# Decay exponents in half-chunk products and inverse roots as GpSimd powers in a hybrid encoder block

## The chip, the cores and the metric

One Trainium2 chip, eight NeuronCores, one sequence of 4096 tokens per core; nothing is exchanged between the cores. The metric is device time in microseconds of the slowest core.

## The reference, cut to what matters

One layer: x plus a gated mixer, then plus a gated mixture of experts, with adaptive RMSNorms; the mixer is half gMLP, half a bidirectional Mamba-2 scan in chunks of 128 tokens with 16 heads. What the change touches is the decay inside a chunk and every inverse root:

```python
def rmsnorm(x, g):
    y = xf * lax.rsqrt(jnp.mean(xf * xf, axis=-1, keepdims=True) + EPS)
def ssd_chunked(x, dt, a, bm, cm):          # per direction
    a_cs = jnp.cumsum(da, axis=-1)
    lower = jnp.tril(jnp.ones((SSD_CHUNK, SSD_CHUNK), dtype=bool))
    seg = a_cs[..., :, None] - a_cs[..., None, :]
    decay_in = jnp.exp(jnp.where(lower, seg, -jnp.inf))
    y_diag = jnp.einsum('bcgls,bcgrls,bcsgrp->bclgrp', scores, decay_in, xr)
```

The backward direction is the same on the flipped sequence, so its decay matrix is the upper triangle; both meet on the diagonal. The roots are those of both adaptive norms, of gMLP's LayerNorm and RMSNorm, of the scan's gated norm (two groups) and of the final norm.

## The kernel before, in words

The program is built as a list of operations with their reads and writes. A planner, `Prog._place` (L182), orders the queue of every engine: at each step it takes the operation that can start first by planned durations, ties by program order, within a window of operations and with PSUM banks given by class (L554). `flush` (L304) emits the queues and semaphores. Each engine then runs its queue in that order. DMAs are issued from SP's queue, indirect ones and the weight conversions from GpSimd's (POOL).

There are 32 chunks of 128 tokens and 8 tiles of 512. The profile falls into start-up and four stretches:

- **Stage A** (about 97 to 822 us) goes through the tiles backwards. `front` (L674) loads and normalises x, transposes it to hT; `proj` (L717, matmul L724, eviction L727) computes the scan's input channels; `dt_tile` (L741) computes time steps and their cumulative sums, splits them into three bf16 terms, transposes them, copies g (log of dt less the cumulative sum) to gT (L819) and stores the sums to cs_s (L821); `conv` (L824, matmul L831) follows, then four times `chunk` (L838).
- In `chunk` the decay exponent of head h at (s, l) is g[s,h] + cs[l,h]. Per group of four heads and per direction, one matmul makes it: lhsT is gT (48 rows of g's terms and three rows of ones), rhs is RR (48 rows that select a head, three rows that hold cs, loaded per chunk from cs_s). A second matmul adds the direction's mask by the identity (L883), and ACT takes the exp (L885) into Ef or Eb: 16 matmuls and 8 exps of 512 columns per chunk. DVE then, per half of the heads, adds Eb to Ef (L892) and multiplies by the scores scT (L894). The y products follow (L915, L918), then the store y_s.
- **Stage B** (822 to 1990 us) goes through the chunks forwards: `zpart`, `gmlp`, `ssd`, `outp`, and every fourth chunk `router`, which ends in eight indirect scatters tok_s (L1349) on POOL. Each chunk takes four roots with `rpow` (L1141): at L1169 and L1186 (gMLP), L1238 (scan, two columns, ahead of yb L1240) and L1261 (second norm). y_s is read back as yv (waited for at L1233).
- Stage C (1990 to 2440 us) runs the experts on gathered tiles; the tail gathers their outputs (L1574), adds, takes eight four-column roots (L1584) and stores.

The root, `rsqrt` (L428), is two Newton steps from an integer guess: six DVE instructions for one column (L433, L435, L449, L454, L449, L456), eight for more (L451 and L452 in place of L449). It is called 8 times in A, 128 times in B and 8 times in the tail.

40 conversion jobs (`wjob`, L985) are POOL-queue DMAs (wz_s L990, wc_s L993 and L995); each is marked to come after the last operation built so far, 22 in A and 18 in B. After every fourth chunk of B that operation is the last scatter tok_s.

Of the kernel before, what the change touches and what calls it, by code (L numbers as in the profile page):

```python
# [423 lines left out]
RM = 2.0 / (1.0 + 8.75e-4)  # L424
RLAM = (2.0 * RM ** 3) ** 2


def rsqrt(P, eng, src, skeys, dst, dkeys, tmp, n, w, plus=None):  # L428

    x_, a_, y_ = [tmp[:, i, 0:w] for i in range(3)]  # L430
    T = [tmp]
    op = P.op
    op(eng, lambda e: e.tensor_scalar(out=x_, in0=src, scalar1=RLAM, scalar2=RLAM * n * EPS, op0=ALU.mult, op1=ALU.add),  # L433
       reads=skeys + T, writes=T, dur=0.17)
    op(eng, lambda e: e.tensor_scalar(out=y_.bitcast(I32), in0=x_.bitcast(I32), scalar1=-0.5, scalar2=1597463007.0, op0=ALU.mult, op1=ALU.add),  # L435
       reads=T, writes=T, dur=0.17)
    for i in range(2):
        if eng == "pool":
            k_, o_, ok = (-3.0, y_, T) if i == 0 else (-3.0 * RM * RM, dst, dkeys)
            op(eng, lambda e: e.tensor_tensor(out=a_, in0=y_, in1=y_, op=ALU.mult), reads=T, writes=T, dur=0.2)  # L440
            if w == 1:
                op(eng, lambda e, k_=k_: e.tensor_scalar(out=a_, in0=a_, scalar1=x_, scalar2=k_, op0=ALU.mult, op1=ALU.add), reads=T, writes=T, dur=0.2)
            else:
                op(eng, lambda e: e.tensor_tensor(out=a_, in0=a_, in1=x_, op=ALU.mult), reads=T, writes=T, dur=0.2)
                op(eng, lambda e, k_=k_: e.tensor_scalar(out=a_, in0=a_, scalar1=k_, scalar2=None, op0=ALU.add), reads=T, writes=T, dur=0.2)
            op(eng, lambda e, o_=o_: e.tensor_tensor(out=o_, in0=a_, in1=y_, op=ALU.mult), reads=T, writes=ok, dur=0.2)
            continue
        if w == 1:
            op(eng, lambda e: e.scalar_tensor_tensor(out=a_, in0=y_, scalar=x_, in1=y_, op0=ALU.mult, op1=ALU.mult), reads=T, writes=T, dur=0.17)  # L449
        else:  # L450
            op(eng, lambda e: e.tensor_tensor(out=a_, in0=y_, in1=y_, op=ALU.mult), reads=T, writes=T, dur=0.17)  # L451
            op(eng, lambda e: e.tensor_tensor(out=a_, in0=a_, in1=x_, op=ALU.mult), reads=T, writes=T, dur=0.17)  # L452
        if i == 0:
            op(eng, lambda e: e.scalar_tensor_tensor(out=y_, in0=a_, scalar=-3.0, in1=y_, op0=ALU.add, op1=ALU.mult), reads=T, writes=T, dur=0.17)  # L454
        else:
            op(eng, lambda e: e.scalar_tensor_tensor(out=dst, in0=a_, scalar=-3.0 * RM * RM, in1=y_, op0=ALU.add, op1=ALU.mult),  # L456
               reads=T, writes=dkeys, dur=0.17)
# [1232 lines left out]
```

How the kernel before makes its waits and increments, by code:

```python
                def body(h, e=e, lst=order[e]):  # L373
                    for o in lst:
                        for sem, val in plan[id(o)]:
                            h.wait_ge(sem, val)
                        ins = o.fn(h)
                        if o.is_dma:
                            ins.then_inc(o.dsem, 16)
                        elif o.sig:
                            ins.then_inc(self.esem[e], 1)
                    ck = self.clock[e]
                    for e2 in ENGS:
                        if e2 != e and self.cnt[e2] > ck.get(("e", e2), 0):
                            h.wait_ge(self.esem[e2], self.cnt[e2])
                    for g, (sem, tot, lst) in self.dma_sems.items():
                        if tot > ck.get(("d", g), 0):
                            h.wait_ge(sem, tot)
```

## Time and profile before

| what | us |
|---|---|
| median of three runs | 2603.32 |
| lowest, highest run | 2598.89, 2618.89 |
| span of the profiled execution (slowest core) | 2598.8 |
| spans of the eight cores | 2578.4 to 2598.8 |
| PE, DVE, ACT, POOL busy in that span | 1696.9, 1494.4, 1022.3, 400.6 |

The span runs from the first to the last instruction of the slowest core; the timed runs count a little more. Busy times are averages over stages with different limits, so what counts is read by stage. The chain of waits goes back from the last instruction to what released each step; a share of it is time that the end depended on.

### The profile page before, as it was taken

The numbers are of one execution on the slowest core, as the hardware profiler recorded it, in microseconds if no ns is written. First come the engines' busy times: TensorE is split into PE (matmuls) and PEld (weight loads), VectorE is DVE, ScalarE is ACT, GpSimd is POOL, SyncE is SP. The second block draws the span as 40 slices with busy tenths as digits, with TensorE's granted clock in tenths as the row PEclk, the third lists the DMA queues.
The fourth block names the chain that finished last, engine by engine and source line by source line (L and its number), as shares of the span: only waits on it lengthen the run. The fifth ranks groups of instructions, "written<-read, shape, count | busy, mean of one in ns | idle before, by whom it ended". The sixth has DMA issues, their size and how long they took to land.

```text
span 2598.8 us, 33363 instructions; the slowest of 8 cores (2578.4 to 2598.8 us)
## 1 busy us (share of the span) xinstructions
PE 1696.9 (65%) x9933; PEld 830.7 (32%) x10115; DVE 1494.4 (58%) x3108; ACT 1022.3 (39%) x1612; POOL 400.6 (15%) x433
## 2 busy tenths in 40 slices
PE   0587767888784787855784757677753477888400
PEld 0343333443342343422331323233331244444200
DVE  2456737774573587654674645567576244444597
ACT  4254544564462454433342423434341233333221
POOL 0000000000000000102010010101011444445462
PEclk9898888899997898878886878888876699999755
DMA  8447886355788644467448464573720668878598
GB/s 219 124 139 193 187 171 179 125 152 132 153 205 164 174 132 123 65 129 68 115 68 112 102 69 95 65 132 77 126 68 29 222 233 278 273 258 267 164 292 277
DMA packets 183073, 400.01 MB, mean 154 GB/s; under 512 B 75858, under 2 KB 88278, under 8 KB 173426
## 3 DMA queue, kind: packets, MB, share of 16 engines
q1 hardware_dynamic: 141650, 250.52, 31.6%
q0 software_dynamic: 41248, 147.36, 30.2%
q8 instruction: 85, 1.39, 0.2%
q14 instruction: 90, 0.74, 0.1%
HBM read 451.87 MB, written 166.77 MB: 238 GB/s over the span
## 4 chain that ended last, share of the span: by engine, by line
PE 37%; DMA 26%; issue 13%; DVE 13%; ACT 8%; SPq 1%; POOL 1%; DVEq 1%; another core or an unknown queue 0%; ACTq 0%; POOLq 0%
DMA yv<-y_s 9%; PE PS L1133 8%; PE PS L1255 7%; PE PS L1492 5%; PE PS L724 4%; DMA y_s<-yt 3%; PE PS L831 3%; DMA wt<-wc_s,IDXW 2%; PE PS L1518 2%; PE PS L1152 2%; DMA xin<-x 2%; PE PS L882 1%; PE PS L883 1%; DMA wo_s<-wob 1%; DMA convw_t<-convw 1%
## 5 line engine op out<-in xcount | busy, mean ns | idle before, releaser
L1133 PE MATMUL PS<-wz,hTc 128*128 128x512 bf16 x1505 | 397.2, 409 | 59.4 <-ACT gu L1160 43.5
L1255 PE MATMUL PS<-wout,yT 128*128 128x512 bf16 x1004 | 264.8, 427 | 147.8 <-DVE rtn L449 135.2
L1133 PEld LDWEIGHTS PS<-wz,hTc 128*128 128x128 bf16 x1536 | 155.6, 104 | 264.1 <-issue 120.3
L1255 PEld LDWEIGHTS PS<-wout,yT 128*128 128x128 bf16 x1024 | 107.9, 107 | 303.2 <-issue 212.9
L1492 PE MATMUL PS<-wt,hsT 128*128 128x512 bf16 x732 | 183.4, 392 | 21.3 <-DMA wt<-wc_s,IDXW 18.5
L1269 ACT ACTIVATE h2T<-PS 128x1024 bf16<-128x1024 bf16 x32 | 32.7, 1023 | 361.0 <-PE PS L1152 361.0
L724 PE MATMUL PS<-hT,winx 128*128 128x512 bf16 x751 | 168.1, 380 | 9.6 <-ACT pre L727 7.9
L1349 POOL DMA_INDIRECT tok_s<-c2t,idx_all x64 | 72.2, 1127 | 546.9 <-DVE lgt L1278 307.5
L1522 DVE TENSOR_TENSOR yst<-PS,gate_bc 128x1024 bf16<-128x1024 f32 x95 | 116.1, 1224 | 51.3 <-PE PS L1518 31.2
L1233 DVE TENSOR_TENSOR yv<-yv,ytm 128x1024 f32<-128x1024 f32 x31 | 37.9, 1223 | 182.9 <-DMA yv<-y_s 182.9
L993 POOL DMA_DIRECT2D wc_s<-w13p x32 | 17.0, 531 | 804.1 <-DVE lgt L1278 203.4
L1484 ACT ACTIVATE hsT<-PS 128x1024 bf16<-128x1024 bf16 x95 | 96.9, 1021 | 95.8 <-PE PS L1152 91.4
L831 PE MATMUL PS<-pre,dgall 128*128 128x512 bf16 x468 | 115.6, 404 | 20.7 <-DVE pre L732 12.4
L882 PE MATMUL PS<-RR,gT 128*128 128x512 bf16 x231 | 95.9, 415 | 45.8 <-ACT Eb L885 14.5
L1495 ACT ACTIVATE s<-PS 128x256 bf16<-128x256 f32 x95 | 36.3, 383 | 210.8 <-PE PS L1492 165.6
L883 PE MATMUL PS<-cbf_t 128*128 128x512 bf16 x256 | 107.3, 419 | 14.0 <-DVE hT L705 11.2
L1518 PE MATMUL PS<-wt,aT 128*128 128x512 bf16 x370 | 96.5, 383 | 30.2 <-DVE aT L1508 25.7
L1474 POOL DMA_INDIRECT wt<-wc_s,IDXW x95 | 95.0, 1000 | 128.5 <-PE PS L1152 50.8
L727 ACT ACTIVATE pre<-PS,bxbc_t 128x512 bf16<-128x512 f32 x96 | 65.9, 687 | 115.7 <-PE PS L724 115.4
L1477 POOL DMA_INDIRECT hst<-h_s,IDXT x95 | 95.7, 1008 | 86.6 <-PE PS L1152 62.3
L1496 DVE TENSOR_TENSOR at<-PS,s 128x256 bf16<-128x256 f32 x95 | 40.2, 424 | 117.7 <-ACT s L1495 97.8
L724 PEld LDWEIGHTS PS<-hT,winx 128*128 128x128 bf16 x768 | 74.6, 98 | 101.8 <-issue 14.8
(299 smaller groups left out, 3455.0 us busy)
## 6 DMA issues: line engine op xcount, KB each, us to landing
wc_s<-w13p POOLq DMA_DIRECT2D x32, 1024.0 KB, 13.8
ys_s<-yst SPq DMA_DIRECT2D x95, 256.0 KB
xin<-x SPq DMA_DIRECT2D x32, 512.0 KB, 5.5
xin<-w_ada SPq DMA_DIRECT2D x32, 512.0 KB, 7.3
y_s<-yt SPq DMA_DIRECT2D x32, 512.0 KB
wc_s<-w2p POOLq DMA_DIRECT2D x32, 512.0 KB, 18.6
xr<-x SPq DMA_DIRECT2D x32, 512.0 KB
yv<-y_s SPq DMA_DIRECT2D x32, 512.0 KB, 9.4
```

The source lines that it names most:

```text
L724: ins = e.matmul(v.ap(), lhsT=winx[:, k, j * 128:(j + 1) * 128], rhs=hT[:, k, :], start=(k == 0), stop=(k == 7))
L831: ins = e.matmul(v.ap(), lhsT=dgall[:, j, kk, :], rhs=pre[:, j, kk:kk + TL], start=(kk == 0), stop=(kk == 4))
L882: e.matmul(vr.ap(), lhsT=gt_[:, c4 * 2 + d, :], rhs=rr[:, d, q * 512:(q + 1) * 512], start=True, stop=False)
L883: return e.matmul(vr.ap(), lhsT=ident_bf, rhs=mk, start=False, stop=True)
L1133: e.matmul(v.ap(n, 1), lhsT=hT_[:, k, :], rhs=wz[:, k, c0:c0 + 512], start=(k == 0), stop=False)
L1255: ins = e.matmul(vo.ap(n, 1), lhsT=yt_[:, kc, :], rhs=wout3[:, kc, n * 512:(n + 1) * 512], start=(kc == 0), stop=(kc == 15))
L1474: dma("pool", lambda e: e.indirect_dma_start(out=wt[i % NSTR][:], out_offset=None, in_=wc_d[:, :], in_offset=IOA(ap=IDXW[:, t:t + 1], axis=0),
L1477: dma("pool", lambda e: e.indirect_dma_start(out=hst[i % NH][:], out_offset=None, in_=h2_d[:, :], in_offset=IOA(ap=IDXT[:, t:t + 1], axis= ...
L1484: op("act", lambda e: e.activation(out=o_[:].rearrange("p k l -> p (k l)"), in_=v.ap().bitcast(BF16), func=AF.Copy), writes=[v, o_], dur=1.05)
L1492: ins = e.matmul(v.ap(), lhsT=h_[:, k, :], rhs=w_[:, k * 512:(k + 1) * 512], start=(k == 0), stop=(k == 7))
L1518: ins = e.matmul(v.ap(n, 1), lhsT=a_[:, k, :], rhs=w_[:, 4096 + k * 1024 + n * 512:4096 + k * 1024 + (n + 1) * 512], start=(k == 0), stop= ...
L1522: op("dve", lambda e: e.tensor_tensor(out=y_[:], in0=v.ap(), in1=gate2_bc[:], op=ALU.mult), reads=[gate2_bc], writes=[v, y_], dur=1.22)
```

## The change

Decay: the forward and backward exponents of a chunk are written into one product by halves of the chunk. Of the 128 x 128 square of one head, two diagonal 64 x 64 blocks need both directions, and the two others need one direction each. For each half of the heads there are three matmuls of 512 columns (eight heads by 64 columns): two fill the column halves of ef (forward in one, and what the off-diagonal block needs), the third makes the second direction's diagonal blocks, Eb [128, 16, 64]. The mask is 64 further rows of the same contraction (rows 54 to 117), constants in RR and GL. GL replaces gT; it is filled by two ACT and two DVE copies per tile in place of one DVE copy. Two adds work on 64 partitions each (1024 elements), one multiply on 2048 elements; each add waits for exps of both head halves. Two more stores per tile (cb_s) and one more load per chunk (12 KB) carry the sums by half-chunks. At start-up the constants come by DMA (two of 768 KB, two of 240 KB in place of four of 192 KB and two of 6 KB), and the memsets of RR and gT go.

Roots: each `rsqrt` becomes two POOL instructions, an add and a power with the exponent -0.5.

Others: PSUM class P has banks 0 to 5 instead of 0 to 3; the planner's PE cost rises (1980 for 2080); operations get a field `slack`, 0 everywhere.

```diff
-    return 0.03 + max(cols / 2080.0, 0.062 * nmm)
+    return 0.03 + max(cols / 1980.0, 0.062 * nmm)
...
+def rsqrt(P, src, skeys, dst, dkeys, tmp, n, w, nhalf):
+    x_ = tmp[:, 0:w]
+    P.op("pool", lambda e: e.tensor_scalar(out=x_, in0=src, scalar1=n * EPS, scalar2=None, op0=ALU.add),
+         reads=skeys, writes=[tmp], dur=0.25)
+    P.op("pool", lambda e: e.tensor_tensor(out=dst, in0=x_, in1=nhalf[:, 0:w], op=ALU.pow),
+         reads=[tmp, nhalf], writes=dkeys, dur=0.35)
...
-    P.classes = {"P": [0, 1, 2, 3], "R": [0, 1, 2, 3], "Y": [4, 5, 6, 7], "G": [0, 1, 2, 3], "S": [4, 5, 6, 7],
+    P.classes = {"P": [0, 1, 2, 3, 4, 5], "R": [0, 1, 2, 3], "Y": [4, 5, 6, 7], "G": [0, 1, 2, 3], "S": [4, 5, 6, 7],
...
+        op("act", lambda e: e.activation(out=gl[0:48, :, 2, :], in_=pv()[:, :, 1, :], func=AF.Copy), writes=[v4, (gl, 0)], dur=0.62)
+        op("act", lambda e: e.activation(out=gl[0:48, :, 0:2, 0:64], in_=up(pv()[:, :, 0, 0:64]), func=AF.Copy), writes=[v4, (gl, 1)], dur=0.62)
+        op("dve", lambda e: e.tensor_copy(out=gl[0:48, :, 1, 64:128], in_=pv()[:, :, 0, 64:128]), writes=[v4, (gl, 2)], dur=0.3)
+        op("dve", lambda e: e.tensor_copy(out=gl[0:48, :, 0, 64:128], in_=pv()[:, :, 1, 64:128]), writes=[v4, (gl, 3)], dur=0.3)
...
-                    e.matmul(vr.ap(), lhsT=gt_[:, c4 * 2 + d, :], rhs=rr[:, d, q * 512:(q + 1) * 512], start=True, stop=False)
-                    return e.matmul(vr.ap(), lhsT=ident_bf, rhs=mk, start=False, stop=True)
...
+        for hh in range(2):
+            for i in range(3):
+                vr = P.ps(1, "R")
+                hs = slice(8 * hh, 8 * hh + 8)
+                if i < 2:
+                    rv = rr[:, 0:2048].rearrange("p (h l) -> p h l", l=128)[:, hs, 64 * i:64 * i + 64]
+                    Eo, rk, wk = ef[:, hs, 64 * i:64 * i + 64], (rr, "row"), (ef, hh, i)
+                else:
+                    rv = rr[:, 2048 + 512 * hh:2560 + 512 * hh].rearrange("p (h l) -> p h l", l=64)
+                    Eo, rk, wk = Eb[:, hs, :], (rr, "row2"), (Eb, hh)
+                op("pe", lambda e, vr=vr, i=i, rv=rv: e.matmul(vr.ap().rearrange("p (h l) -> p h l", l=64), lhsT=gl[:, c4, i, :], rhs=rv,
+                                                               start=True, stop=True), reads=GK + [rk], writes=[vr], dur=tpe(512))
+                op("act", lambda e, vr=vr, Eo=Eo: e.activation(out=Eo, in_=vr.ap().rearrange("p (h l) -> p h l", l=64), func=AF.Exp),
+                   writes=[vr, wk], dur=tact(512), tab="exp")
+        for i in range(2):
+            ps_, ls = slice(64 * i, 64 * i + 64), slice(64 * i, 64 * i + 64)
+            op("dve", lambda e, ps_=ps_, ls=ls: e.tensor_tensor(out=ef[ps_, :, ls], in0=ef[ps_, :, ls], in1=Eb[ps_], op=ALU.add),
+               reads=[(ef, 0, i), (ef, 1, i), (Eb, 0), (Eb, 1)], writes=[(ef, 0, i), (ef, 1, i)], dur=0.69)
```

## Rows read from the trace of the kernel before

**Rows 1.** table by stage (us; busy and count per engine; clock; DMA share, GB/s)

```profile
97.00:822.00 725.00, 556.48 (x3587) 272.22 (x3652) 436.04 (x701) 361.80 (x615) 32.65 (x64) 0.91 0.65 159
822.00:1990.00 1168.00, 803.74 (x4200) 375.70 (x4279) 699.84 (x1818) 455.94 (x645) 84.56 (x94) 0.82 0.53 100
1990.00:2440.00 450.00, 323.38 (x2058) 170.18 (x2096) 196.81 (x367) 131.23 (x193) 199.71 (x199) 0.91 0.70 235
2440.00:2598.00 158.00, 0.00 (x0) 0.00 (x0) 124.14 (x160) 36.78 (x64) 78.95 (x64) 0.51 0.82 261
```

**Rows 2.** chain of waits, stage A: shares by line, longest piece

```profile
by line: PE PS L724 14.3%; DMA y_s<-yt 11.7%; issue 9.9%; PE PS L831 9.0%; DMA xin<-x 5.1%; PE PS L882 4.6%; PE PS L883 4.6%; DMA wo_s<-wob 4.3%; DMA xin<-w_ada 3.1%; ACT Eb L885 2.7%; ACT Ef L885 2.2%; DVE yt L922 2.0%; DVE Ef L894 1.6%; D
...
764.32 28.25 DMA y_s<-yt
```

**Rows 3.** chain of waits, stage B: shares by line, longest piece

```profile
by line: DMA yv<-y_s 21.1%; PE PS L1133 16.9%; PE PS L1255 14.5%; issue 13.7%; PE PS L1152 2.1%; DMA gt<-w_sT 2.1%; DVE gt L1184 2.0%; DVE gt L1182 1.9%; PE PS L1134 1.9%; ACT junk L1185 1.7%; DMA cyf<-n2r 1.3%; ACT L1160 1.3%; ACT gu L1160
...
1355.02 39.20 DMA yv<-y_s
```

**Rows 4.** page: GB/s in 40 slices; costliest groups: start-up memset

```profile
GB/s 219 124 139 193 187 171 179 125 152 132 153 205 164 174 132 123 65 129 68 115 68 112 102 69 95 65 132 77 126 68 29 222 233 278 273 258 267 164 292 277
...
L607 DVE MEMSET RR<- 128x2048 f32 x2 | 3.5, 1765 | 1.9 <-PEq L471 1.6 <-issue 0.4
```

**Rows 5.** costliest groups, decay lines (busy us, mean ns | idle before, releaser)

```profile
L883 PE MATMUL PS<-cbf_t 128*128 128x512 bf16 x256 | 107.3, 419 | 14.0 <-DVE hT L705 11.2 <-issue 1.4 <-ACT Eb L885 0.5
...
L882 PE MATMUL PS<-RR,gT 128*128 128x512 bf16 x231 | 95.9, 415 | 45.8 <-ACT Eb L885 14.5 <-ACT Ef L885 13.8 <-DVE hT L705 10.9
...
L885 ACT ACTIVATE Eb<-PS 128x512 bf16<-128x512 f32 x128 | 76.6, 598 | 39.0 <-PE PS L883 36.5 <-DVE carry L943 1.3 <-DVE Ef L894 0.9
...
L892 DVE TENSOR_TENSOR Ef<-Ef,Eb 128x1024 bf16<-128x1024 bf16 x64 | 43.5, 683 | 7.8 <-ACT Eb L885 7.5
L894 DVE TENSOR_TENSOR Ef<-Ef,scT 128x1024 bf16<-128x1024 bf16 x64 | 43.0, 682 | 1.7 <-ACT scT L875 1.5
```

**Rows 6.** PE timeline, 94 pipelined projection matmuls; page: projection group

```profile
425.85 20.88 PE L724 MATMUL PS<-hT,winx 128*128 128x512 bf16 x94
...
L724 PE MATMUL PS<-hT,winx 128*128 128x512 bf16 x751 | 168.1, 380 | 9.6 <-ACT pre L727 7.9
```

**Rows 7.** table by stage, the roots' scratch tile rtn alone, stage B

```profile
822.00:1990.00 1168.00, 135.67 (x832) 0.82 0.53 100
```

**Rows 8.** chain of waits around one chunk's yb: first and last of two roots

```profile
1441.03 0.15 DVE rtn L433
...
1442.48 0.07 DVE sm L456
...
1443.74 0.17 DVE rtn L433
...
1445.61 0.17 DVE sm L456
```

**Rows 9.** GpSimd copy E_F (ns min/median/max); timeline at its slowest

```profile
L784 POOL COPY E_F<-dw x8: 236/466/1233, 104.7 to 729.5; 128x64 f32<-128x64 f32 x8
...
382.47 1.25 DVE L927 TENSOR_TENSOR xw<-xs,dw 128x1024 bf16<-128x1024 bf16 x1
382.59 1.23 POOL L784 COPY E_F<-dw 128x64 f32<-128x64 f32 x1
```

**Rows 10.** timelines: first and last scatter of a train; a root on DVE

```profile
1054.95 1.33 POOL L1349 DMA_INDIRECT tok_s<-c2t,idx_all  x1 [72.43 <-DVE idx_all L1346]
...
1064.48 0.97 POOL L1349 DMA_INDIRECT tok_s<-c2t,idx_all  x1 [0.30 <-issue]
...
1060.31 0.17 DVE L433 TENSOR_SCALAR rtn<-sm 128x2 f32<-128x2 f32 x1 [1.96 <-ACT junk L1236]
```

**Rows 11.** waits in stage B on GpSimd (us, times, longest); its timeline

```profile
POOL wc_s L993 <- DMA tok_s<-c2t,idx_all: 61.8, 4, 21.2
...
1376.48 0.52 POOL L993 DMA_DIRECT2D wc_s<-w13p  x1 [21.22 <-DMA tok_s<-c2t,idx_all]
```

More of the change, by code:

```diff
@@ L172, in op, with dma @@
         return o
-    def dma(self, eng, fn, group, reads=(), writes=(), nbytes=65536, after=(), dur=None):
+    def dma(self, eng, fn, group, reads=(), writes=(), nbytes=65536, after=(), dur=None, slack=0.0):
         o = self.op(eng, fn, reads, writes, after=after)
@@ L212, in _place @@
                         continue
-                    r = o.ready
+                    r = o.ready + o.slack
                     ok = True
@@ L421, in tdve @@
     return 0.157 + n / (960.0 * mode)
[L424 to L457, printed above, removed]
@@ L575, in build_nc @@
     stt = [P.sbuf("stt%d" % i, [128, 8], F32) for i in range(2)]
-    rtm = [P.sbuf("rtm%d" % i, [128, 3, 4], F32) for i in range(2)]
+    rtm = [P.sbuf("rtm%d" % i, [128, 4], F32) for i in range(2)]
     dws = [P.sbuf("dw%d" % i, [128, 10, CPT * 32], F32) for i in range(2)]
@@ L604, in build_nc @@
     op("act", lambda e: e.activation(out=cact[:], in_=cc_t[:], func=AF.Silu), reads=[cc_t], writes=[cact], tab="silu")
-    for i in range(2):
-        op("dve", lambda e, i=i: e.memset(RR[i][:].rearrange("p a b -> p (a b)").bitcast(F32), 0.0),
-           writes=[(RR[i], "sel"), (RR[i], "row")], dur=2.2)
-        op("dve", lambda e, i=i: e.memset(gT[i][:].rearrange("p a b -> p (a b)").bitcast(F32), 0.0),
-           writes=[(gT[i], "g"), (gT[i], "one")], dur=0.6)
+    op("pool", lambda e: e.memset(nhalf[:], -0.5), writes=[nhalf], dur=0.3)
     vm = P.ps(1, "Y")
@@ L684, in front @@
             xts.append(xt)
-        rsqrt(P, "dve", st[:, 0:4], [(st, i) for i in range(4)], st[:, 4:8], [(st, "r")], tm, D, 4)
+        rsqrt(P, st[:, 0:4], [(st, i) for i in range(4)], st[:, 4:8], [(st, "r")], tm, D, 4, nhalf)
         for c4 in range(CPT):
@@ L876, in chunk @@
            writes=[vs, scT], dur=0.38)
[L877 to L878 removed]
+        GK = [(gl, i) for i in range(4)] + [(gl, "one"), (rr, "sel")]
+        for hh in range(2):
+            for i in range(3):
                 vr = P.ps(1, "R")
[L881 to L887 removed]
@@ L888, in chunk @@
-        for g in range(2):
-            hs = slice(g * 8, g * 8 + 8)
-            kk = [(ef, 2 * g), (ef, 2 * g + 1)]
-            kb = [(Eb, 2 * g), (Eb, 2 * g + 1)]
-            op("dve", lambda e, hs=hs: e.tensor_tensor(out=ef[:, hs, :], in0=ef[:, hs, :], in1=Eb[:, hs, :], op=ALU.add),
-               reads=kk + kb, writes=kk, dur=0.69)
-            op("dve", lambda e, hs=hs, g=g: e.tensor_tensor(out=ef[:, hs, :], in0=ef[:, hs, :], in1=bcm(scT[:, g, :], [128, 8, 128]), op=ALU.mult),
-               reads=kk + [scT], writes=kk, dur=0.69)
+                hs = slice(8 * hh, 8 * hh + 8)
@@ L919, in mmy @@
             return ins
-        op("pe", mmy, reads=[(pre, j) for j in range(8)] + [Ddiag, xs_, ytt] + [(ef, q) for q in range(4)], writes=[vy], dur=tpe(2048, 24))
+        op("pe", mmy, reads=[(pre, j) for j in range(8)] + [Ddiag, xs_, ytt] + EK, writes=[vy], dur=tpe(2048, 24))
         if c < NCH - 1:
@@ L1031, in build_nc @@
     sm = [P.sbuf("sm%d" % i, [128, 16], F32) for i in range(3)]
-    rtm2 = [P.sbuf("rtn%d" % i, [128, 3, 4], F32) for i in range(4)]
+    rtm2 = [P.sbuf("rtn%d" % i, [128, 4], F32) for i in range(4)]
     lng_bc = P.sbuf("lng_bc", [128, D], BF16)
@@ L1458, in build_nc @@
     sc = [P.sbuf("sc%d" % i, [128, 8], F32) for i in range(2)]
-    rtc = [P.sbuf("rtc%d" % i, [128, 3, 4], F32) for i in range(2)]
+    rtc = [P.sbuf("rtc%d" % i, [128, 4], F32) for i in range(2)]
     pg = P.sbuf("pg", [128, NCH * 2], F32)
@@ L1583, in build_nc @@
                reads=[x_], writes=[(s_, c % 4), "junk"], dur=1.25)
-        rsqrt(P, "dve", s_[:, 0:4], [(s_, i) for i in range(4)], s_[:, 4:8], [(s_, "r")], rtc[q % 2], D, 4)
+        rsqrt(P, s_[:, 0:4], [(s_, i) for i in range(4)], s_[:, 4:8], [(s_, "r")], rtc[q % 2], D, 4, nhalf)
         for c in range(4 * q, 4 * q + 4):
```

87 lines of the change are left out of this document (51 added, 36 removed).

## The prediction

> **What bounds the kernel now.** I read four views: the table by stage, the chain of waits cut to stages A and B, the costliest groups, and GpSimd's timeline. Every sum below is made against the profiled execution, span 2598.8 us. The median of the three runs is 2603.32 us, 4.5 us more; I add those 4.5 us to the predicted span.
>
> The table by stage [rows 1] shows four stretches with different limits. In A (725 us) PE is busy 77%, DVE 60%, ACT 50%, at a granted clock of 0.91. In B (1168 us) PE is busy 69%, DVE 60%, DMA 53%, and the clock is only 0.82. In the tail nothing runs on PE. The change edits A (decay, and eight roots), B (128 roots) and the tail (eight roots); stage C holds no edited line.
>
> The chain through A [rows 2] says what ends last there. Matmuls of the projection and the convolution lead; the two decay matmul lines take 4.6% each and the two exps 2.7% and 2.2%. Transfers named in the same row (y_s, xin twice, wo_s) add up to 24%, in lumps of up to 28 us. So work taken from PE and ACT pays in A, but about a quarter of the chain is transfers that don't get shorter.
>
> The chain through B [rows 3] is led by one wait: reading the normalised y back (yv), 21.1% or 246 us, again in lumps, the longest 39.2 us. Work saved just ahead of such a lump is partly lost in it.
>
> **Part 1, start-up.** The loads of constants grow. Before: four of 48 x 4 KB and two of 6 KB, 0.80 MB; after: two of 768 KB and two of 240 KB, 2.06 MB. The first slice of the page runs at 219 GB/s [rows 4], so 1.27 MB is 5.8 us if nothing hides it and 0 if it goes beside the other loads. I take +3, because these loads are queued among others that the first tile needs too. DVE's memsets of RR and gT go (two of 1.76 us and two smaller); DVE then waits for its first inputs anyway, so 0.
>
> **Part 2, decay exponents.** Per chunk 16 matmuls of 512 columns become 6 and 8 exps become 6. Of A's chain the matmuls hold 9.2% of 725, or 66.7 us [rows 2]; 10 of 16 go: -41.7. Checked from the other side: 320 matmuls fewer, at 0.222 us from start to start (94 of the same shape in 20.88 us, [rows 6]), is 71 us; that is the end of the range for them. Their own mean of 0.415 to 0.419 us [rows 5] counts pipelined time twice. The exps hold 4.9% of 725, or 35.5 us; 2 of 8 go: -8.9.
>
> Against that: before, the first add and multiply [rows 5] began after half the exps and only 0.683 + 0.682 = 1.37 us followed the last exp. Now each add needs both head halves, so two adds and one multiply of double size, 2.73 us, follow the last. That is 1.37 x 32 = 44 us if it were all on the chain; but the chain row gives the old multiply 1.6% (11.6 us), and the planner puts other matmuls between, so I take +6, bounds 0 and 44. The tile's copy (one on DVE) becomes two on ACT and two on DVE; at the exp's 0.6 us [rows 5] the ACT part is 16 x 0.6 = 9.6 us on an engine busy 50%: +1, bounds 0 and 10. The strided operands and outputs are not in the trace of before: I take the 512-column price, and the range holds the rest. Banks of class P grow from four to six: the projection waited 7.9 us for ACT to free one [rows 6], but the added banks are taken from the pairs of class Y: -2, bounds -8 and +8. Two more stores per tile and one 12 KB load per chunk go through SP's queue: 0 if the planner issues them early; if not, they add to the lumps. Sum -42 - 9 + 6 + 1 - 2 = -46. A quarter of the chain is transfers that stay, and a faster chain meets them earlier; I keep three quarters: **-35**, bounds -71 and 0.
>
> **Part 3, roots on GpSimd, in stage B.** 832 DVE instructions leave, 135.7 us of busy time [rows 7]; that is the end for a gain if DVE were the bound, which at 60% it isn't. Of latency: the chain around one chunk [rows 8] shows a one-column root from 1441.03 to 1442.55, 1.52 us, and a two-column one from 1443.74 to 1445.78, 2.04 us. The replacement is two GpSimd instructions. No power stands in this trace; the nearest rows are GpSimd's own small copies (128x64), 0.236 at best, 0.466 median and 1.233 at worst [rows 9]. I take 0.24 twice and some 0.13 for each of two hops between engines, 0.75 us, since the operands are 1 or 2 columns instead of 64. Two of the chunk's four roots lie on that piece of chain: (1.52 + 2.04 - 1.5) x 32 = 66 us. Half goes into the yv lumps and the conversion traffic: **-33**, bounds -136 and +45 (the latter at 1.23 us per instruction: 4.92 - 3.56 = 1.36 per chunk).
>
> The copy that took 1.23 us [rows 9] ran beside a DVE product of two SBUF operands which began 0.12 us before it; both ended at about 383.8. The Trainium skill ("SBUF — State Buffer", section "Who interferes with whom") says that such a DVE instruction and a GpSimd instruction that reads SBUF share a port, held for the whole instruction by whichever began first. The trace agrees with it in this row. By the rule the price of a root would depend on what DVE runs; that result is the rival "port" below.
>
> GpSimd's queue is in order, and it isn't empty. Every four chunks eight scatters tok_s follow each other in a train, from 1054.95 to 1065.45, 10.5 us [rows 10]; seven trains begin inside B. DVE ran roots in that very stretch: a two-column root from 1060.31 on. On GpSimd it stands behind the train. A root that arrives at random waits 5.3 us; PE is busy 69% in B, so about a quarter of that is covered by queued matmuls: 4 x 7 = **+28**, bounds 0 and 74 (7 x 10.5). Second, the weight conversions' transfer wc_s waits on this queue for the scatters to land: 61.8 us in four waits [rows 11], and roots behind it wait too. The longest, 21.2 us until 1376.48, lies inside the 39.2 us yv lump of [rows 3], so there it costs nothing; 40.6 us is the upper bound and I take **+7**. What is late next after these roots is yb and the yv transfer.
>
> **Part 4, tail and the rest.** Eight roots in the tail stand among 64 gathers that hold GpSimd 78.95 of 158 us [rows 1]: at most 8 x 2 = 16 gained, and 8 x 5.3 = 42 lost if each met a train; gathers come early against the sums that use them: -1. The planner's PE cost rises by 5% (1980 in place of 2080) and reorders every queue; I can't price that, the range has it. The new slack is 0 everywhere.
>
> Sum: +3 - 35 - 33 + 28 + 7 - 1 = **-31**; 2598.8 - 31 + 4.5 = **2572 us**, 1.2% faster.
>
> **Rivals.**
> *Queue (slower).* Place: GpSimd in B. The roots meet the trains at full price: +74 and +40.6 in place of +28 and +7. 2572 + 80 = **2652**. For it: the root inside the train of [rows 10], and that PE's order is fixed, so a late root stops PE. Against: the planner knows that the scatters occupy GpSimd and can place other work. It decides from 66 us: 3 - 35 - 33 - 1 = -66, so above 9.4 us per train on the chain the kernel is slower.
> *Port (same).* Roots cost the median copy, 0.466 per instruction, as 2 x 0.466 + 0.26 = 1.19 in place of 0.75: 0.44 x 2 x 32 = 28 us more, **2600**. For it: six in ten of DVE's time is busy, and the copies' median is twice the minimum. Against: the roots' operands are far smaller.
> *Hidden (same).* Faster A and B only wait longer for y_s, xin and yv: A -5, B's roots -5, trains +5: 2598.8 + 3 - 5 - 5 + 5 + 4.5 = **2601**. For it: 24% and 21.1% of the chains are transfers in lumps. Against: matmuls are the larger part of both.
> *Full gain.* All of A's -46 and the roots' -66, with the trains covered (+5): 2598.8 + 3 - 46 - 66 + 5 + 4.5 = **2499**.
> *The change doesn't do what it says:* the counts (6 and 6; two instructions a root) are plain in the diff; not a case by itself.
>
> **How the numbers follow.** Forecast 0.42 (its own range 2550 to 2595), queue 0.18, port 0.10, hidden 0.12, full gain 0.18. About 1% (26 us) is what measurement of this kernel can tell from no change: the bounds are 2577 and 2629. Faster: full gain 0.18 and two thirds of the forecast, 0.28, together 0.46. Slower: queue 0.18 and a fifth of port and hidden, 0.04, together 0.22. The rest, 0.32, is within 1%. The range, 2497 to 2648, takes in the full gain at 2499 and stops just short of the queue's full price.
>
> **What would show it.** Right: A 25 to 45 us shorter, six decay matmuls per chunk, ACT's exps at about 0.6 us in spite of the strides; DVE busy in B near 560 us; power instructions of 0.2 to 0.3 us. Wrong: A unchanged with longer xin or y_s waits (hidden); powers of 0.5 to 1.2 us beside two-operand DVE work (port); DVE or ACT in B waiting for roots which start right after a tok_s train, or after wc_s (queue); exps well above 0.6 us. A cheaper power and empty trains would put the time below 2550.

## The result, and the profile of the changed kernel

The changed kernel takes 0.93 of the time of before, interval 0.925 to 0.935: 2426.6 and 2431.4 us, against 2598.9 to 2618.9. (Executions in a slower state, mostly with a lower clock on one die, are left out of every comparison of times; three kernels have a profile from such a one only, marked * in the table of runs.) I had forecast 2572 us and a range from 2497.

Line 1 of the page and the table by stage of the changed kernel, to be read against [rows 1]; the cuts are at this kernel's own stage ends:

```profile
PE 1620.0 (67%) x9795; PEld 815.4 (34%) x9795; DVE 1352.2 (56%) x2120; ACT 1002.4 (41%) x1568; POOL 567.1 (23%) x722
...
97.00:805.00 708.00, 520.46 (x3320) 263.16 (x3321) 430.81 (x631) 336.79 (x569) 37.85 (x71) 0.85 0.66 160
805.00:1831.00 1026.00, 756.74 (x4291) 369.18 (x4288) 594.60 (x1063) 462.32 (x648) 227.03 (x364) 0.87 0.59 116
1831.00:2250.00 419.00, 326.70 (x2084) 168.84 (x2085) 177.98 (x288) 129.94 (x191) 187.94 (x189) 0.94 0.75 255
2250.00:2429.00 179.00, 1.89 (x8) 0.69 (x8) 119.06 (x99) 36.78 (x64) 105.68 (x80) 0.52 0.73 233
```

In this view A is 17 us shorter, B 142, C 31, and the tail is 21 us longer. The cuts between B and C are not alike, though: [rows 1] cuts at 1990, the view above behind the last index product of the routing, which the kernel before ends at 2020. Cut there, B is 172 us shorter and C as before. The slowest cores of two runs need not be alike either, so I also measured the stage ends on all eight cores' traces: last product with Ef, last index product (about 40 us behind the last output product, in both kernels), last matmul, last instruction of a compute engine. Mean over the cores:

| stage, us | before | after | difference | forecast |
|---|---|---|---|---|
| start-up | 97.3 | 95.5 | -2 | +3 |
| A | 732.8 | 705.3 | -27 | -35 |
| B | 1182.0 | 1012.8 | -169 | +2 |
| C | 416.8 | 415.4 | -1 | 0 |
| tail | 148.0 | 166.1 | +18 | -1 |

Nearly everything unexpected is in B; the tail's +18 is the rest. The groups of the edited lines, changed kernel (as in [rows 5]):

```profile
L429 POOL TENSOR_TENSOR sm<-rtn,nhalf 128x1 f32<-128x1 f32 (+1 forms) x128 | 81.2, 635 | 18.1 <-issue 0.4 <-POOL rtn L427 0.4
...
L867 PE MATMUL PS<-RR,GL 128*128 128x512 bf16 x192 | 77.5, 434 | 54.5 <-ACT Ef L869 20.8 <-DMA RR<-cs_s 17.3 <-ACT Eb L869 8.7
L869 ACT ACTIVATE Ef<-PS 128x512 bf16<-128x512 f32 x128 | 71.7, 599 | 63.5 <-PE PS L901 41.1 <-PE PS L867 21.7
L427 POOL TENSOR_SCALAR rtn<-sm 128x1 f32<-128x1 f32 (+1 forms) x128 | 52.1, 408 | 463.6 <-ACT junk L1168 221.8 <-DVE sm L1150 158.9 <-ACT junk L1219 48.8
```

The counts are as forecast: 192 products and 192 exps (128 into Ef, 64 into Eb) and two instructions per root. The strided exps take 599 ns against 598. A power takes 635 ns on average and an add 408, plus a gap between them; from the start of the add to the end of the power I measure 1.21 us on average, where I had taken 0.75. Newton took 1.52 and 2.04 in the one chunk of [rows 8], but that was a good case: over all roots of B (eight cores) it took 4.67 us for one column and 3.55 for two from the first instruction to the end of the last (medians 2.41 and 3.16), because DVE does other work, and waits, between a root's instructions. How much of the 169 us that makes can't be read from it; the experiments tell.

What changed is on DVE's queue. First the kernel before, at the yv wait of 39.2 us in [rows 3], on DVE:

```profile
1354.06 0.89 DVE L1240 TENSOR_SCALAR yb<-yv,sm 128x512 bf16<-128x512 f32 x2
...
1359.99 0.16 DVE L454 SCALAR_TENSOR_TENSOR rtn<-rtn 128x1 f32<-128x1 f32 x1
1394.31 1.23 DVE L1233 TENSOR_TENSOR yv<-yv,ytm 128x1024 f32<-128x1024 f32 x1 [34.17 <-DMA yv<-y_s]
1395.46 0.68 DVE L1244 COPY yT<-PS 128x1024 bf16<-128x1024 bf16 x1
1396.06 0.21 DVE L449 SCALAR_TENSOR_TENSOR rtn<-rtn 128x1 f32<-128x1 f32 x1
1396.37 0.16 DVE L456 SCALAR_TENSOR_TENSOR sm<-rtn 128x1 f32<-128x1 f32 x1
```

DVE stands 34.17 us at the add L1233, which wants chunk 16's y. That read could be issued only when yb of chunk 14 (L1240, the first row) had freed the buffer. Behind the add in the queue stands the copy L1244: it is chunk 14's second half of yT, whose transposes PE had finished at 1360, and PE's output product of chunk 14 needs it. Behind it again is the rest of a root that was cut in two (L449). On PE:

```profile
1359.58 0.61 PE L1152 MATMUL PS<-cbf_t,yb 128*128 128x128 bf16 x8
...
1363.70 0.38 PE L1134 MATMUL PS<-bias,e 128*128 128x512 bf16 x1
1396.29 4.00 PE L1255 MATMUL PS<-wout,yT 128*128 128x512 bf16 x9 [32.21 <-DVE rtn L449]
```

The trace names the root L449, which DVE had just run, but by the program the output product waits for the two halves of yT and for no root; the copy had ended at 1396.14. So a transfer for chunk 16 holds up work of chunk 14, and PE idles 32.21 us. In the changed kernel the same three steps, for chunks 15 and 17, stand so:

```profile
1315.84 0.89 DVE L1223 TENSOR_SCALAR yb<-yv,sm 128x512 bf16<-128x512 f32 x2 [5.45 <-POOL sm L429]
1316.64 0.68 DVE L1172 COPY yT<-PS 128x1024 bf16<-128x1024 bf16 x1
...
1318.53 0.68 DVE L1227 COPY yT<-PS 128x1024 bf16<-128x1024 bf16 x1
...
1322.42 1.23 DVE L1216 TENSOR_TENSOR yv<-yv,ytm 128x1024 f32<-128x1024 f32 x1 [0.65 <-DMA yv<-y_s]
```

yb, then both copies of yT (L1172, L1227), and the add L1216 only after them; it waits 0.65 us. I counted in the traces for how many of 30 chunks the copy comes after the add of the chunk after next ("late copies"): 23 before, none after. In the kernel before a late copy started 17.9 us after the start of its yb on average, the others 5.8.

The waits view of the kernel before had a row for it, which the prediction does not use; the longest of its eight waits is the one above.

```profile
PE PS L1255 <- DVE rtn L449: 135.2, 8, 32.2
```

### The profile page after: what moved, and what is told of

The parts are those of the page before. It is cut to its first block, busy times and chain, and to the rows that moved or that the text cites. A ratio compares the mean times of both kernels' runs of the same rounds, so it can differ in the third digit from the quotient of the medians.

```text
span 2429.6 us, 31447 instructions; the slowest of 8 cores (2384.1 to 2429.6 us)
## 1 busy us (share of the span) xinstructions
PE 1620.0 (67%) x9795; PEld 815.4 (34%) x9795; DVE 1352.2 (56%) x2120; ACT 1002.4 (41%) x1568; POOL 567.1 (23%) x722
## 4 chain that ended last, share of the span: by engine, by line
PE 31%; DMA 26%; issue 14%; DVE 14%; ACT 6%; POOL 5%; SPq 2%; DVEq 0%; another core or an unknown queue 0%; POOLq 0%; ACTq 0%
PE PS L1116 6%; PE PS L1238 5%; DMA wt<-wc_s,IDXW 5%; PE PS L1475 5%; DMA yv<-y_s 4%; PE PS L808 3%; DMA tok_s<-c2t,idx_all 3%; DMA wo_s<-wob 3%; PE PS L1135 2%; PE PS L1501 2%; DMA xin<-w_ada 2%; PE PS L693 2%; DMA y_s<-yt 1%; DMA BCc<-C_s 1%; DMA convw_t<-convw 1%
## 5 line engine op out<-in xcount | busy, mean ns | idle before, releaser
L1116 PE MATMUL PS<-wz,hTc 128*128 128x512 bf16 x1536 | 385.8, 396 | 17.4 <-ACT gu L1143 12.4
L1238 PE MATMUL PS<-wout,yT 128*128 128x512 bf16 x1024 | 235.3, 390 | 6.3 <-DVE yT L1227 3.1
L1475 PE MATMUL PS<-wt,hsT 128*128 128x512 bf16 x760 | 188.7, 393 | 29.6 <-DMA wt<-wc_s,IDXW 29.1
L693 PE MATMUL PS<-hT,winx 128*128 128x512 bf16 x768 | 176.7, 390 | 4.6 <-DVE hT L674 3.3
L427 POOL TENSOR_SCALAR rtn<-sm 128x1 f32<-128x1 f32 (+1 forms) x128 | 52.1, 408 | 463.6 <-ACT junk L1168 221.8
L1238 PEld LDWEIGHTS PS<-wout,yT 128*128 128x128 bf16 x1024 | 101.1, 100 | 131.4 <-issue 22.2
L867 PE MATMUL PS<-RR,GL 128*128 128x512 bf16 x192 | 77.5, 434 | 54.5 <-ACT Ef L869 20.8
L1168 ACT ACTIVATE junk<-gt 128x1024 bf16<-128x1024 f32 x32 | 33.8, 1057 | 187.2 <-DVE gt L1167 128.0
L1475 PEld LDWEIGHTS PS<-wt,hsT 128*128 128x128 bf16 x760 | 72.6, 100 | 112.0 <-issue 41.6
L1557 POOL DMA_INDIRECT yg<-ys_s,IDXP x64 | 95.2, 1488 | 57.1 <-DVE xc L1562 22.3
```

Of the source, the lines that this page charges most:

```text
L693: ins = e.matmul(v.ap(), lhsT=winx[:, k, j * 128:(j + 1) * 128], rhs=hT[:, k, :], start=(k == 0), stop=(k == 7))
L867: op("pe", lambda e, vr=vr, i=i, rv=rv: e.matmul(vr.ap().rearrange("p (h l) -> p h l", l=64), lhsT=gl[:, c4, i, :], rhs=rv, start=True, st ...
L1116: e.matmul(v.ap(n, 1), lhsT=hT_[:, k, :], rhs=wz[:, k, c0:c0 + 512], start=(k == 0), stop=False)
L1238: ins = e.matmul(vo.ap(n, 1), lhsT=yt_[:, kc, :], rhs=wout3[:, kc, n * 512:(n + 1) * 512], start=(kc == 0), stop=(kc == 15))
L1475: ins = e.matmul(v.ap(), lhsT=h_[:, k, :], rhs=w_[:, k * 512:(k + 1) * 512], start=(k == 0), stop=(k == 7))
L1557: dma("pool", lambda e, y_=y_, c=c, k=k: e.indirect_dma_start(out=y_[:, k, :], out_offset=None, in_=ys_d[:, :], in_offset=IOA(ap=IDXP[:, c ...
```

## The experiments

Each group of runs had its own chip and its own runs of before (medians 2609 to 2647 us), so a ratio is to before on the same chip, and stage lengths of different groups can differ by 2%. The columns A, B and tail are means over eight cores, as above; "at add" is how long DVE stood at the yv add in B, "PE idle" how long PE idled during that and in all of B. For before_yv3 the first of its two runs is shown.

| kernel | ratio (interval) | A | B | tail | late copies | at add | PE idle in it, in B |
|---|---|---|---|---|---|---|---|
| before | 1 | 733 | 1182 | 148 | 23 | 160 | 100, 371 |
| after | 0.930 (0.925 to 0.935) | 705 | 1013 | 166 | 0 | 67 | 29, 256 |
| roots_only | 0.925 (0.915 to 0.935) | 743 | 981 | 165 | 0 | 62 | 25, 232 |
| decay_only | 0.992 (0.986 to 0.998) | 735 | 1172 | 148 | 20 | 173 | 101, 366 |
| plan_only | 0.923 (0.913 to 0.933) | 719 | 1019 | 146 | 2 | 112 | 35, 254 |
| decay_roots | 2451 and 2417 us of 2640 | 738 | 996 | 165 | 0 | 101 | 36, 243 |
| before_yvc | 2551 and 2515 us of 2647 | 733 | 1094 | 148 | 0 | 132 | 83, 323 |
| decay_yvc* | 0.941 (0.930 to 0.952) | 750 | 1083 | 148 | 0 | 146 | 76, 263 |
| after_yvc | 0.944 (0.934 to 0.954) | 724 | 1040 | 165 | 0 | 55 | 33, 282 |
| after_tail | 0.932 (0.921 to 0.943) | 719 | 1036 | 146 | 0 | 71 | 30, 278 |
| before_yv3 | 0.909 (0.901 to 0.917) | 727 | 955 | 148 | 9 | 29 | 12, 204 |
| before_convA* | 1.021 (1.010 to 1.031) | 914 | 1058 | 146 | 23 | 40 | 10, 264 |
| dve_ballast | 0.956 (0.950 to 0.963) | 712 | 1067 | 171 | 0 | 122 | 54, 308 |
| after_yv3_tail | 0.911 (0.904 to 0.918) | 719 | 975 | 145 | 0 | 2 | 0, 225 |
| decay_yv3 | 0.918 (0.913 to 0.923) | 739 | 959 | 146 | 9 | 32 | 15, 207 |
| roots_yv3 | 0.917 (0.912 to 0.921) | 738 | 934 | 165 | 5 | 0 | 0, 191 |
| after_banks4 | 0.952 (0.947 to 0.956) | 760 | 1045 | 166 | 0 | 82 | 22, 277 |
| roots_yv3_tail* | 0.897 (0.891 to 0.902) | 743 | 949 | 145 | 5 | 0 | 0, 203 |
| decay_yv3_double | 0.913 (0.907 to 0.919) | 737 | 957 | 145 | 9 | 27 | 11, 205 |

(Where no ratio stands, there are two comparable runs and no interval; both are shown, with the median of before.)

**The parts of the change, each alone.** roots_only is the kernel before with the new `rsqrt`; decay_only with the new `dt_tile`, `chunk` and constants; plan_only has two lines of the change; decay_roots is the changed kernel without those two:

```diff
-    return 0.03 + max(cols / 2080.0, 0.062 * nmm)
+    return 0.03 + max(cols / 1980.0, 0.062 * nmm)
...
-    P.classes = {"P": [0, 1, 2, 3], "R": ...
+    P.classes = {"P": [0, 1, 2, 3, 4, 5], "R": ...
```

> The kernel before with the roots alone as two GpSimd instructions (decay, PSUM classes and planner cost as before). Theory 'roots': stage B's loss of about 169 us (mean of the cores) comes from the roots leaving DVE; then B falls from 1182 to about 1010 to 1040 us here too, the tail grows by about 18 us, and the whole is near 2450 us (ratio 0.94). Rival 'order': B's loss comes from queues that were planned anew with other PE costs and banks; then B stays above 1120 us and the whole is above 2560 us. Rival 'queue': the roots alone make it slower, above 2630 us.

> The kernel before with the new decay exponents alone (roots on DVE, PSUM classes and planner cost as before). 'Roots' and 'order' agree on stage A: 25 to 40 us shorter than 733. They differ on B: 'roots' expects 1182 within 30 us, so the whole near 2575 (0.99); if B falls by over 80 us the gain in B has nothing to do with where the roots run.

> The kernel before with only the planner's PE cost (1980 for 2080) and class P on six banks. 'Roots': within 1.5% of before, B 1182 within 30 us. 'Order': B shorter by 60 us or more, the whole below 2545 us (0.98).

> The changed kernel with the planner's PE cost and class P put back to before (new decay and GpSimd roots stay). 'Roots': within 1.5% of the changed kernel, near 2430 us (0.935). 'Order': half or more of B's gain is gone, the whole above 2500 us.

The roots alone bring the whole gain, and so does plan_only, which moves no work at all: it changes a planning cost and a list of banks, and B loses 163 us. 'Roots' fails on plan_only; 'order', which I had tied to the planner's costs and banks, fails on roots_only and decay_roots. But every edit that changes an operation's engine or length makes the planner order all queues anew, so roots_only has another order too. What the four kernels with a short B share, and the two with a long one lack, is the column of late copies: 0 to 2 against 20 and 23. The decay alone is worth 0.8%, at the limit of the measurement, and its A, which both theories had 25 to 40 us shorter, stays at 735.

**The order alone.** before_yvc changes one number in `loads`, so that the planner expects a y read of 12.5 us (and, in its formula, no longer lets it delay the other reads):

```diff
-            reads=[("y_d", c)], writes=[yv[c % 2]], nbytes=1 << 19)
+            reads=[("y_d", c)], writes=[yv[c % 2]], nbytes=(1 << 20) + 1)
```

> The kernel before with one constant changed: the planner is told a y read-back (yv) of 12.5 us from issue instead of 3.9, nothing else; every operation is the same. Theory 'order on DVE': in the kernel before, the copy of a chunk's second half of yT stands on DVE behind the add that waits for the y read of the chunk after next (23 of 30 chunks), so PE's output product waits for a transfer that was issued only after yb; with the new cost the copy goes first, no late copies, B falls from 1182 to 980 to 1040 us, the whole to 2390 to 2450 us (0.92 to 0.94). Rival 'DVE time': the 832 Newton instructions are still on DVE, so B stays above 1120 us. Rival 'PE cost': what helped was the planner's higher PE cost; then B stays above 1120 us as well.

> The new decay exponents alone, with the same planner constant for yv. 'Order on DVE': B near that of before with the constant (980 to 1040 us); the decay's own worth is then read from stage A of the two, 20 to 40 us shorter than with the old decay, the whole 0.5 to 1.5% under it. Rival 'DVE time': B above 1120 us.

> The changed kernel with the planner's constant for yv (12.5 us). Its copies are not late already, so 'order on DVE' expects within 1.5% of the changed kernel, 2400 to 2460 us; a gain of over 3% would mean that y reads cost the changed kernel as well.

No late copy is left, and B falls by 88 us, half of what it had to. My theory was too narrow: DVE still stands 132 us at the add, and other work stands behind it. On DVE's timeline of before_yvc:

```profile
1500.61 0.68 DVE L1244 COPY yT<-PS 128x1024 bf16<-128x1024 bf16 x1
...
1516.38 1.23 DVE L1184 TENSOR_TENSOR gt<-gt,gu 128x1024 f32<-128x1024 f32 x1
1540.25 1.22 DVE L1233 TENSOR_TENSOR yv<-yv,ytm 128x1024 f32<-128x1024 f32 x1 [22.65 <-DMA yv<-y_s]
...
1542.72 0.15 DVE L433 TENSOR_SCALAR rtn<-sm 128x1 f32<-128x1 f32 x1
```

```profile
1545.34 1.15 ACT L1187 ACTIVATE ya<-gt,sm 128x1024 bf16<-128x1024 f32 x1 [24.16 <-DVE sm L456]
```

The copy L1244 is early now, but the Newton root of gMLP (L433 at 1542.72), whose input ACT had ready at 1518.9, starts 24 us later behind the add. ACT's scaling (the second view), and PE's transposes behind it, wait for that root. It is the same fault with another victim, and here the roots' move to GpSimd can help: a root on GpSimd isn't in the queue that the y read blocks. decay_yvc has no late copy either, and its B of 1083 misses the 980 to 1040 as before_yvc's does; its A says nothing of the decay, since its profile is marked *. after_yvc misses its 1.5% narrowly.

**The wait itself.** before_yv3 gives the y read a third buffer and takes one from the residual for its space, so a read goes out a chunk earlier:

```diff
-    xr = [P.sbuf("xr%d" % i, [128, D], F32) for i in range(3)]
-    yv = [P.sbuf("yv%d" % i, [128, 16, 64], F32) for i in range(2)]
+    xr = [P.sbuf("xr%d" % i, [128, D], F32) for i in range(2)]
+    yv = [P.sbuf("yv%d" % i, [128, 16, 64], F32) for i in range(3)]
...
```

before_convA marks all 40 conversions in A; dve_ballast adds to the changed kernel the old Newton roots on DVE, into a scratch.

> The kernel before with three buffers for the y read-back (yv) and, for the space, two instead of three for the residual (xr). Theory 'y read': what stage B of the kernel before loses is DVE's queue standing at the add behind a y read that is issued only after yb of two chunks earlier; with a third buffer the read goes out a chunk earlier, the add finds its data, and B falls to 980 to 1040 us with roots on DVE and the old planner costs (0.92 to 0.94 of before). Rival 'DVE time': the 832 Newton instructions hold B above 1080 us.

> The kernel before with all 40 weight conversions marked in stage A, none in B. 'Y read': the y reads in B get short (no conversion traffic beside them), so B falls to 970 to 1040 us although late copies stay, while A grows by 40 to 100 us; the whole is 40 to 130 us shorter or less. If B stays above 1120 us, the length of the y reads is not what counts.

> The changed kernel, which in addition still takes every root by Newton on DVE, into a scratch that nobody reads (the GpSimd roots are the ones used). 'DVE time': if DVE's occupancy by 832 small instructions in B is what the change saved, B goes back by half or more of 169 us, above 1100 us. 'Y read': B stays below 1060 us, as long as the planner keeps the copies ahead of the adds.

With a third yv buffer in place of one of xr, and the old decay, Newton on DVE and the old planner costs, the kernel takes 0.909 of before (0.901 to 0.917), less than the changed kernel's 0.930 (0.925 to 0.935). B is 955 us, although nine copies are late and 832 Newton instructions are on DVE, because the add mostly finds its data. (This edit plans the queues anew as well.) The add's row in the waits view of B, in the kernel before and here:

```profile
DVE yv L1233 <- DMA yv<-y_s: 182.9, 15, 34.2
```

```profile
DVE yv L1233 <- DMA yv<-y_s: 42.9, 3, 23.8
```

before_convA: with hardly a conversion beside the reads (4 of B's 38 transfers of before are left) DVE stands 40 us at the add instead of 160, and B loses 124 us with all 23 copies late. Where the trace shows a y read's landing, it took 11.0 us on average before, 19 of 128 over 20 us and the longest 39.2; here it took 6.7, and none of 96 is over 20. So the long reads come from the conversion traffic, and long reads are what hurts. Two of my numbers missed: B is 1058, not 970 to 1040, and A grows by 181 us, not 40 to 100, so that the whole gets longer instead of shorter. dve_ballast falls between its theories: B is 54 us longer, DVE stands 122 us at the add. The table by stage for the scratch shows what it carries:

```profile
805.00:1880.00 1075.00, 130.75 (x832) 0.86 0.61 108
```

DVE's time thus counts for something, but here for a third of the 169 us at most, and part of that is the longer stand at the add (PE idles 54 us in it instead of 29).

**The parts again, with the wait gone.**

> The kernel before with three yv buffers and two for xr, a second time, as the base for the two runs beside it: 0.90 to 0.92 of before, B near 955 us, A near 727 us.

> The same base with the new decay exponents. If the decay is worth what the prediction's sum gave stage A (35 us), A falls from 727 to about 692 us and the whole by 30 to 40 us against the base. If A is held by its transfers (theory 'hidden'), A falls by 15 us or less and the whole stays within 1% of the base.

> The same base with the roots as GpSimd powers, everywhere. If roots off DVE are worth something in B by themselves, B falls from 955 by 20 us or more. If they only helped where a y read stood in DVE's way, B stays within 15 us of the base or above, the tail is 17 to 20 us longer, and the whole is 10 to 30 us above the base.

On one chip: base 0.916 (0.910 to 0.922), decay 0.918, roots 0.917. Neither part is worth anything that can be measured in the whole. The roots take 35 us off B (969 in this run of the base, 934), 11 of them PE's idling at the add, and put 19 on the tail and 8 on A. The decay takes nothing off A: 739 against 729.

**Where the decay's matmuls went.** Of the 71 us of pipelined matmuls that I removed, PE's busy time in A shows only about half. (Over the whole of A, mean of the cores, it falls by 33 us.) Rows of the table by stage, 97 to 810 us, for the base, decay_yv3, and decay_yv3_double, which issues each of the six products twice and is otherwise the same queue for queue:

```diff
...
+                    for _ in range(2):
+                        ins = e.matmul(vr.ap().rearrange("p (h l) -> p h l", l=64), lhsT=gl[:, c4, i, :], rhs=rv, start=True, stop=True)
...
```

```profile
97.00:810.00 713.00, 549.05 (x3560) 263.66 (x3559) 421.64 (x679) 354.78 (x601) 31.18 (x59) 0.91 0.65 155
```

```profile
97.00:810.00 713.00, 514.58 (x3134) 258.76 (x3188) 411.48 (x647) 329.42 (x550) 29.89 (x57) 0.82 0.64 152
```

```profile
97.00:810.00 713.00, 533.96 (x3410) 258.65 (x3410) 415.02 (x653) 334.14 (x553) 29.81 (x57) 0.88 0.65 156
```

> The new decay on the base with three yv buffers, each of the six decay products issued twice into the same bank, with the planner's cost and so every queue's order unchanged: 192 matmuls of 512 columns more in A, 43 us of PE at 0.222 us each. Theory 'clock': the saved matmuls had kept the clock up; with half of them back the granted clock in A rises from 0.84 to 0.87 or more, and A gets no longer than 10 us, or shorter, beside 739. Rival 'transfers': the clock stays below 0.85 and A grows by 5 to 45 us.

The last three columns are the granted clock, DMA share and GB/s. Over all eight cores the clock is 0.914, 0.839 and 0.888. Among the kernels without * it is 0.90 to 0.92 in every one with the old decay, and 0.82 to 0.85 in every one with the new, but for this last. 192 useless matmuls, 43 us at 0.222, cost nothing: A is 737 against 739, and PE's busy time grows by 18 us (mean of the cores) instead of 43. So part of what the removed matmuls save is given back by the rest of A's matmuls, which run at the lower level (1.2 GHz) for more of the stage; and what is left of the saving isn't on the path that sets A's end. The chains of waits through A (mean over the cores) show where it went: the decay products hold 17 us less in decay_yv3 than in the base (36 and 53), but the convolution's products hold 14 more, DVE's instructions 26 more, and transfers stay as they were (199 and 205). No run takes these apart.

**Banks and tail.** after_banks4 is the changed kernel with class P on banks 0 to 3; after_tail has the tail's eight roots as before, after_yv3_tail that and the third buffer; roots_yv3_tail is roots_yv3 with the tail's roots as before.

> The changed kernel with class P back on banks 0 to 3; decay, roots and the planner's PE cost stay. Theory 'banks': the projection and the decay products share four banks again, and A goes back from 705 to 730 us or more; the whole 15 to 40 us above the changed kernel's 2427 to 2431 at 0.93 of before. Rival 'PE cost': A stays within 12 us of 705.

> The changed kernel with the eight roots of the tail put back on DVE (Newton), the rest on GpSimd. Theory 'gathers': in the tail the power stands between the gathers on GpSimd's queue and DVE waits for it; then the tail falls from 166 to 145 to 150 us and the whole by 15 to 20 us against the changed kernel. Rival: the tail grew because stage B and C end earlier and it meets other traffic; then it stays above 160 us.

> The changed kernel with three yv buffers (two for xr) and the tail's eight roots on DVE. 'Y read' expects the rest of the wait for y (67 us of DVE at the add, 29 us of PE idle in it, mean of the cores) to go: B 960 to 1010 us, the tail 146 us, the whole 2330 to 2410 us (0.90 to 0.92 of before).

> The kernel before with three yv buffers (two for xr), GpSimd roots in A and B, Newton on DVE in the tail. From the runs of its parts: A near 735, B near 935, tail 146, so some 19 us under the version with all roots on GpSimd: 0.900 to 0.915 of before.

Without the six banks A goes back to 760 us, as expected; the whole is at 0.952, a larger loss than the 15 to 40 us that I had expected, because B is 32 us longer too. after_yv3_tail takes away nearly all of the stand at the add (2 us), and B falls to 975; but with 0.911 it is no faster than before_yv3 with 0.909, so on top of the third buffer nothing that the change does is left to be measured. The column of A sorts by the banks: 705 to 724 us in the six kernels with six, 727 to 760 in the others (before_convA aside). So the banks, an edit that I had priced at -2, are what A's 27 us rest on. In the tail, on GpSimd and DVE of the changed kernel:

```profile
2363.01 0.25 POOL L427 TENSOR_SCALAR rtc<-sc 128x4 f32<-128x4 f32 x1
2363.43 1.08 POOL L1557 DMA_INDIRECT yg<-ys_s,IDXP  x1 [0.17 <-POOL rtc L427]
2364.54 1.06 POOL L429 TENSOR_TENSOR sc<-rtc,nhalf 128x4 f32<-128x4 f32 x1
2365.70 4.93 DVE L1570 SCALAR_TENSOR_TENSOR xc<-xc,sc,fing_bc 128x1024 f32<-128x1024 f32 x4 [4.90 <-POOL sc L429]
```

```profile
DVE xc L1570 <- POOL sc L429: 35.3, 8, 5.2
```

The add, a gather, the power, and DVE's final scaling waits 4.90 us for them, and much the same at all eight roots (second view: total, times, longest); with Newton in the tail it is 146 us again. The whole of after_tail doesn't show the 20 us (0.932, interval 0.921 to 0.943): its A and B came out longer on that chip. roots_yv3_tail, 0.897 (0.891 to 0.902), has the lowest ratio here, without the new decay; that it beats before_yv3 isn't shown, since the intervals touch and the times (2365 and 2378 us against 2370 to 2385) nearly agree.

## Why the prediction was wrong

- **Direction right, size wrong.** The forecast was 31 us, the kernel gained about 180. The excess is in B, and even the direction was luck in part: the two savings that I counted, in A and of the roots, are worth nothing measurable once the y wait is gone.
- **The step that failed** is in part 4: the reorder of every queue, of which I wrote "I can't price that" and which stood at nothing in the sum. It was the largest term: an edit that does little else, plan_only, takes 163 us off B. Nor did I see that it doesn't hang on the PE cost alone: the roots' move plans the queues anew as well, and roots_only and decay_roots lose the late copies at the old cost. Each of the two suffices alone; which did it in the changed kernel can't be told. I took the yv lumps as a property of the transfer, into which savings vanish, and did not look at what stood behind the waiting add on DVE. The trace of before had it: the copy L1244, at 1395.46 behind a wait that ended at 1394.31. The planner counts 3.9 us for a y read (512 KB at 270 GB/s and 2 us) that took up to 39.2, so it puts the add ahead of the copy; plan_only shows that an edit of the costs can turn that over.
- **B's -169 us** are, by the table, 71 us of PE idling while DVE stood at the add (100 to 29), 44 us of other PE idling, and 54 us of PE busy time (811 to 757), the same matmuls at a higher clock: 0.82 in [rows 1], 0.87 above (811 x 0.82 = 665, 757 x 0.87 = 659). What the 44 us were waits for is open.
- **Roots (-33 in B).** Once the y wait is gone they are worth 35 us in B, near the term, but by chance: the latency that I had built it on was wrong, 1.21 us per root, not 0.75, and with 1.21 the term's own working gives (1.52 + 2.04 - 2.42) x 32 / 2 = 18. The port rival's price for a root (1.19) was right, by chance too, since it put both instructions at 0.466 and the rows show 0.41 for an add and 0.64 for a power; its conclusion was not. But a dependence on DVE shows, in both instructions. Beside a DVE sum of two operands in SBUF:

```profile
1296.36 1.23 DVE L1248 TENSOR_TENSOR h<-h,sh_bc 128x1024 bf16<-128x1024 bf16 x1
```

```profile
1296.49 1.18 POOL L427 TENSOR_SCALAR rtn<-sm 128x1 f32<-128x1 f32 x1 [1.70 <-DVE sm L1150]
```

Over the roots of B on all eight cores an add takes 0.23 us on average where DVE runs nothing at its start, 0.22 where DVE runs L1193, which has one operand in PSUM, and 1.01 where it runs an instruction with two operands in SBUF (121 of 1024); a power takes 0.62, 0.57 and 1.40 (31 of 1024). So the rule of the Trainium skill ("SBUF — State Buffer", "Who interferes with whom") is borne out by these rows, and does not decide the time.
- **Queue (+28 and +7).** The mechanism is there. GpSimd and DVE of the changed kernel:

```profile
1292.57 0.66 POOL L976 DMA_DIRECT2D wc_s<-w13p  x1 [33.69 <-DMA tok_s<-c2t,idx_all]
1293.81 0.26 POOL L427 TENSOR_SCALAR rtn<-sm 128x1 f32<-128x1 f32 x1
1294.22 0.57 POOL L429 TENSOR_TENSOR sm<-rtn,nhalf 128x1 f32<-128x1 f32 x1
```

```profile
1294.97 1.28 DVE L1246 SCALAR_TENSOR_TENSOR h<-xr,sm,G_bc 128x1024 bf16<-128x1024 f32 x1 [33.12 <-POOL sm L429]
```

Here wc_s waits 33.69 us for the scatters to land, a root stands behind it, and DVE's L1246 waits 33.12 us for the root. The chain of waits through B gives the landing of the scatters 7.3%, 75 us, on the slowest core, and has the wait above among its lumps:

```profile
by line: issue 17.7%; PE PS L1116 14.9%; PE PS L1238 11.2%; DMA yv<-y_s 9.4%; DMA tok_s<-c2t,idx_all 7.3%; DMA BCc<-C_s 3.2%; POOL sm L429 3.1%; PE PS L1135 2.2%; POOL tok_s L1332 2.2%; POOL rtn L427 2.0%; PE PS L1117 1.8%; ACT junk L1168 1
...
1255.85 36.19 DMA tok_s<-c2t,idx_all
...
1507.69 22.33 DMA tok_s<-c2t,idx_all
```

On the mean of the eight cores the chain through B holds the scatters' landing with 62 us and their train on GpSimd with 30, where the kernel before has neither. So the +28 for the trains was near and the +7 for the landing far too small. It didn't decide, because far more was won at the same time. The wait of the conversions on the scatters wasn't taken out in any run; what a kernel without it would gain is open.
- **Decay (-35 in A).** A fell by 27, but not for my reason: the decay alone gives nothing in A, since the clock takes part of it back and the rest is off A's path, and the kernels with six banks are those with a short A. The size was right by chance.
- **Start-up and tail.** +3 was -2. The tail was -1 and became +18, inside the loss of 42 that I had named, by roots that wait among the gathers.
- **The rivals.** "Hidden" had the decay's size in A right (nothing), but not its cause: the waits for y_s and xin did not grow. "Full gain" at 2499 came nearest and was still too small a gain, for another reason: -46 in A and -61 in B by the savings themselves. "Queue" had a cost that is there (92 us of the chain, of the 115 that it gave), and missed what outweighs it.
